# Small tables loaded from the last x chunk on, and a ring of weight slots widened by six for its last part, in an eight-core hybrid attention and retention step

### Which function is being tuned?

```
q_r = _rotary(zq_r.reshape(b, t, N_RET_HEADS, RET_KEY_DIM), pos)
k_r = _rotary(zk_r.reshape(b, t, N_RET_HEADS, RET_KEY_DIM), pos) * (RET_KEY_DIM ** -0.5)
...
merged = jax.nn.sigmoid(gate_a) * (o_a @ w_branch[:FOX_WIDTH]) + jax.nn.sigmoid(gate_b) * (o_b @ w_branch[FOX_WIDTH:])
...
return jnp.square(jax.nn.relu(h @ w_up)) @ w_down
```

### Which lines change?

First, POOL's loads of cosine, sine, the ten small tables and the first `table` no longer wait until all chunks are squared but until the last x chunk has landed. Second, six more ring slots, called `late`, are laid over the place of `wk` and `wv` and join the five from the first merge gate on (`U_GA[0]`). Units before `U_GA[0]` keep their slots. From there the slots go round in the order of the five ring slots and then `late` 2, 3, 4, 5, 0, 1. The first use of `late` 2 to 5 waits for the last value tile, that of `late` 0 and 1 (which lie over `wk`) for the last slab of the last keys. One semaphore counts the uses of all six `late` slots. Each unit's number of earlier uses of its slot replaces u // RING in the waits. No computing instruction is changed.

```
+LATE = 6
+_late = [(U_GA[0] + n) % RING for n in range(RING)] + [RING + n for n in (2, 3, 4, 5, 0, 1)]
+SLOT = [u % RING if u < U_GA[0] else _late[(u - U_GA[0]) % (RING + LATE)] for u in range(len(UNITS))]
+USE = [SLOT[:u].count(SLOT[u]) for u in range(len(UNITS))]
+SPENT = [USE[u] + 1 if SLOT[u] < RING else sum(1 for s in SLOT[:u + 1] if s >= RING) for u in range(len(UNITS))]
+LAST = [max((v for v in range(u) if SLOT[v] == SLOT[u]), default=-1) for u in range(len(UNITS))]
...
+    late_at = at[0]
     place("wk", [P, 2, DC, P], F32R); place("wv", [P, 2, DC, VW + HF], F32R)
+    late_end, at[0] = at[0], late_at
+    place("late", [P, LATE, D])
...
-    loaded, spent = sems("loaded", RING), sems("spent", RING)
+    loaded, spent = sems("loaded", RING + LATE), sems("spent", RING) + [sem("late_spent")] * LATE
...
     def ring(u):
-        return mem["ring"][:, slot_of(u), :]
+        s = slot_of(u)
+        return mem["ring"][:, s, :] if s < RING else mem["late"][:, s - RING, :]
...
         def load(u):
-            if u >= RING:
-                sp.wait_ge(spent[slot_of(u)], u // RING)
+            if USE[u]:
+                sp.wait_ge(spent[slot_of(u)], SPENT[LAST[u]])
+            elif slot_of(u) >= RING + 2:
+                sp.wait_ge(tile_done, len(TILE))
+            elif slot_of(u) >= RING:
+                sp.wait_ge(slab_done, K_DONE(PAIRS - 1, NS - 1))
...
     def _(pool):
-        pool.wait_ge(squared, DC)
+        pool.wait_ge(x_loaded[DC - 1], 16)
         for name in ("cos", "sin"):
```

More of the change, by code:

```diff
@@ L201, in b_sample @@
     return b_scores(i) + 2 + (GATES[i][1] - GATES[i][0]) * (i == HR - 1)
+LATE = 6
[4 more added lines that the diff above has]
+LAST = [max((v for v in range(u) if SLOT[v] == SLOT[u]), default=-1) for u in range(len(UNITS))]
 def slot_of(u):
-    return u % RING
+    return SLOT[u]
 def memory(nc):
@@ L288, in memory @@
     assert at[0] >= side
+    late_at = at[0]
     place("wk", [P, 2, DC, P], F32R); place("wv", [P, 2, DC, VW + HF], F32R)
+    late_end, at[0] = at[0], late_at
+    place("late", [P, LATE, D])
+    assert at[0] <= late_end
+    at[0] = late_end
     assert at[0] <= hf_end
@@ L386, in wait_loaded @@
     def wait_loaded(engine, u):
-        engine.wait_ge(loaded[slot_of(u)], 16 * (u // RING + 1))
+        engine.wait_ge(loaded[slot_of(u)], 16 * (USE[u] + 1))
     def wait_done(engine, u):
-        engine.wait_ge(spent[slot_of(u)], u // RING + 1)
+        engine.wait_ge(spent[slot_of(u)], SPENT[u])
     def wait_taken(engine, o):
@@ L976, in _ @@
         nc.vector.tensor_scalar(mem["tab_s"][:], mem["tab_s"][:], own_rt2, None, ALU.mult).then_inc(tables_scaled, 1)
-        dve.wait_ge(spent[slot_of(U_QR[-1])], U_QR[-1] // RING + 1)
+        wait_done(dve, U_QR[-1])
         nc.vector.tensor_tensor(mem["h_own"][:], mem["h_own"][:], rs_own.unsqueeze(1).broadcast_to([P, DC, M]), ALU.mult)\
```

### What did one profiled run look like?

One profiled execution on the slowest core, in us unless ns is written; L12 is line 12 of the kernel. 1 busy time (PEld: TensorE's weight loads), 2 busy tenths in 40 slices (PEclk: granted clock), 3 DMA queues, 4 the chain that ended last, 5 costly groups with the idle time before them and its releaser, 6 DMA issues.

```text
span 769.1 us, 13395 instructions; the slowest of 8 cores (765.6 to 769.1 us)
## 1 busy us (share of the span) xinstructions
PE 756.8 (98%) x5719; PEld 747.5 (97%) x5719; DVE 329.2 (43%) x677; ACT 206.2 (27%) x412; POOL 87.8 (11%) x103
## 2 busy tenths in 40 slices
PE   9989999999999999999999999999999999999996
PEld 9989999999999899999999999999999999999996
DVE  5855313245785353334555644555433134332011
ACT  6711101022322122222444433435223301111000
POOL 0343323320001022001101101011020000000000
PEclk9999999999999999999999999999999999999999
DMA  8781525163204782384012112110146698888983
GB/s 267 240 263 55 140 81 159 62 197 100 85 32 145 257 281 83 114 281 131 4 55 68 59 53 66 55 60 17 49 140 204 220 289 275 291 279 278 293 284 129
DMA packets 33435, 118.07 MB, mean 154 GB/s; under 512 B 4296, under 2 KB 4872, under 8 KB 33376
## 3 DMA queue, kind: packets, MB, share of 16 engines
q1 hardware_dynamic: 30384, 109.01, 43.8%
q0 software_dynamic: 2272, 6.26, 2.5%
q10 hardware_dynamic: 720, 1.95, 1.0%
HBM read 114.76 MB, written 2.43 MB: 152 GB/s over the span
## 4 chain that ended last, share of the span: by engine, by line
PE 93%; DMA 4%; DVE 2%; ACT 1%; SPq 0%; issue 0%; DVEq 0%
PE psum L1353 39%; PE psum L1370 22%; PE psum L1592 12%; PE psum L1507 7%; DMA ring<-in_w_ret 2%; PE psum L1660 2%; PE psum L1471 2%; PE psum L1649 2%; DMA x<-in_x_t 1%; DVE rs L905 1%; PE psum L1642 1%; PE psum L1598 1%; PE psum L1639 1%; PE psum L1537 1%; PE psum L1710 1%; PE psum L1732 0%
## 5 line engine op out<-in xcount | busy, mean ns | idle before, releaser
L1370 PE MATMUL psum<-h,wk 128*128 128x384 f32 (+1 forms) x576 | 97.5, 329 | 0.0
L1370 PEld LDWEIGHTS psum<-h,wk 128*128 128x128 f32 x576 | 96.7, 188 | 0.3
L1592 PE MATMUL psum<-wv,h 128*128 128x256 f32 (+1 forms) x768 | 95.6, 284 | 0.0
L1353 PE MATMUL psum<-h_own,ring 128*128 128x136 f32 x768 | 92.6, 279 | 2.7 <-DMA ring<-in_w_ret 2.7
L1353 PEld LDWEIGHTS psum<-h_own,ring 128*128 128x128 f32 x768 | 90.7, 190 | 3.5 <-DVE q_raw L944 3.1
L1592 PEld LDWEIGHTS psum<-wv,h 128*128 128x128 f32 x768 | 93.4, 188 | 0.0
L1370 PE MATMUL psum<-h,w_hi 128*128 128x384 f32 (+1 forms) x288 | 70.7, 329 | 0.0
L1353 PE MATMUL psum<-u,ring 128*128 128x136 f32 x512 | 59.6, 279 | 0.0
L1353 PEld LDWEIGHTS psum<-u,ring 128*128 128x128 f32 x512 | 59.5, 190 | 0.0
L1353 PE MATMUL psum<-h,ring 128*128 128x136 f32 x480 | 55.9, 279 | 0.0
L1353 PEld LDWEIGHTS psum<-h,ring 128*128 128x128 f32 x480 | 55.7, 190 | 0.0
(11 more groups left out here) (264 smaller groups left out, 1106.0 us busy)
## 6 DMA issues: line engine op xcount, KB each, us to landing
ring<-in_w_common SPq DMA_DIRECT2D x125, 512.0 KB, 4.9
ring<-in_w_ret SPq DMA_DIRECT2D x66, 512.0 KB, 5.4
x<-in_x_t SPq DMA_DIRECT2D x7, 544.0 KB, 11.1
hf<-in_x_rows SPq DMA_DIRECT2D x6, 576.0 KB, 4.3
table<-in_table POOLq DMA_DIRECT2D x4, 512.0 KB, 3.9
hf<-in_x_rows ACTq DMA_DIRECT2D x2, 576.0 KB, 6.5
ring<-in_w_ret SPq DMA_DIRECT2D x4, 256.0 KB, 9.2
cos<-in_cos POOLq DMA_DIRECT2D x1, 544.0 KB, 4.2
```

The source lines that it names most:

```text
L1353: last = mm(out, w[:, c * P:(c + 1) * P], rhs(c), start=start and c == 0, stop=stop and c == DC - 1)
L1370: last = mm(out, a[:, c, :], mem["h"][:, b, c, t0:t0 + w], start=(c == 0 and m == 0), stop=(c == DC - 1 and m == 2))
L1592: last = mm(bank(b, n), mem["h"][:, k, c, t * P:(t + 1) * P], mem["wv"][:, a, c, 0:n], start=(c == 0 and m == 0), stop=(c == DC - 1 and m ...
```

### How fast was the old version?

| what | value |
|---|---|
| time, median of 3 runs | 772.79 us (772.01 to 774.0) |
| the profiled execution: its time, its span | 770.93 us, 769.1 us (slowest core, core 0) |
| TensorE matmuls busy | 756.8 us, 98% |
| VectorE, ScalarE, POOL busy | 43%, 27%, 11% |
| DMA moved | 118.07 MB, mean 154 GB/s |
| DMA share on core 0, 500 to 564 us, 564 to 609, 609 to 646 | 0.12, 0.64, 0.90 |
| sizes: a ring unit, `table`, cosine, sine | 512.0 KB, 512.0 KB, 544.0 KB, 544.0 KB |
| sizes: the ten small tables together | 249 KB |

### What was expected?

TensorE, busy 98% of the span, was taken as the bound, so only its waits could be won. Earlier tables 1.9 us, six slots nothing: 772.79 - 1.9 = 770.9 us, own range 770.2 to 771.7, whole range 769.0 to 773.2.

### What happened to the run time?

Faster: a run takes 0.51% less time than it did.

The changed kernel takes 770.43 us (median of six runs, 769.71 to 771.03). The kernel before, run beside it, takes 773.69 us (six runs, 772.01 to 775.55). The ratio is 0.9949 [0.9935, 0.9963]: faster by 0.5%, 3.3 us by the medians.

The account below looks back on a forecast made before the run.

Parts of the forecast that it names:

- within 0.3%: Whole kernel: the change in time stays within 0.3%, 2.3 us, not told from no change; chance 0.49.
- Part one takes the whole stall: Retention queries: earlier tables remove all waiting for query weights, leaving 17.17 us from L1430 to L1441.
- The bytes fit: Before the queries: 4.51 MB of ring units and tables land by 34.7 to 38.2 us; query 3 needs its unit at 40.1.
- The DMA share: DMA engines around the queries: share near full from 25 to 35 us and lower from 40 on.
- Even sharing of two queues: Tables beside query loads: ring and POOL queues share the DMA engines evenly, the ring getting half until the tables are through.
- VectorE is not held up: Squares and remainders before L1430: POOL's earlier issues lie beside two-input work and cost VectorE nothing.
- L1430 starts where it did; L1441 near 49.5 and 52.5: Signs around the queries: L1430's start unchanged, L1441 starting near 49.5 us on core 0 and 52.5 on core 7.
- Part two at nothing: Tail: six more slots bring loads up to 11.1 us earlier but remove no wait; worth nothing.
- the value of the eight cores as they stand: Slowest core: each core's L1430 to L1441 time over 17.17 us removed, 769.1 to 767.2, gain 1.9 us.
- rival one: Queries and tail: full excess and more waiting in the timed runs is won, 3.2 us, to 769.6; chance 0.27.
- the wait did not move on: Rival, queries 0 to 3: tables fight with their units, half or all gain gone, 771.9 to 772.8 us; chance 0.20.
- POOL's issues did not slow VectorE: Rival, before L1430: thirteen POOL issues shut VectorE out, 5.1 us slower, 777.9 us; chance 0.08.

Follow-up runs that it names:

- i1: Only the tables' loads moved to the last x chunk's landing, five slots kept, against the kernel before: 817.24 us beside 810.23, no ratio.
- tables before x: Changed kernel with POOL's first wait for the fourth x chunk (number 3) instead of the last: 805.91 us (four runs), no ratio.
- slots alone: Changed kernel with POOL's first wait back at the last square, so only the six slots differ from before: 793.44 us beside 793.35, no ratio.
- tables alone: Kernel before with only POOL's first wait changed, to the last x chunk: 792.01 us, ratio 0.9996 to the kernel before.
- e runs: First follow-up set, with early tables only, six slots only and the whole change, against the kernel before: 792.01, 793.44 and 792.28 us.
- both again: The changed kernel itself, timed once more against the kernel before: 792.28 us, ratio 0.9987.

### Why was the prediction right or wrong?

It forecast 770.9 us and 770.43 was measured, but this nearness owes something to chance: the kernel before came out at 773.69 in the comparison, not 772.79. From 773.69 the same step would have given 771.8, outside the forecast's own range of 770.2 to 771.7. The difference was forecast as 1.9 us and measured as 3.3. I gave more chance to "within 0.3%" (0.49) than to "faster" (0.43), and faster it was. (From the shares as given these two are 0.50 and 0.42, which changes nothing.)

- *Part one takes the whole stall.* Right, and shown alone by i1: 17.15 us per core, forecast 17.17.
- *The bytes fit.* Right. The 4.51 MB were forecast to take 12.6 to 16.1 us from the landing of the last x chunk, and on core 0 the last of them was in after 13.2. The unit of query 3 had about 7 us to spare, more than the 1.9 of the low bound, since it did not have to wait for the last table.
- *The DMA share.* Right from 25 to 35 us (1.00); "lower from 40 on" was wrong (0.86 and 0.96): the query units alone, 0.524 MB every 1.85 us or 283 GB/s, nearly fill it.
- *Even sharing of two queues.* Not here. At first the ring had 96.0% and POOL's queue 1.3%, and from 30 us on POOL's had nearly all. The Trainium skill, "DMA: Bandwidth & Descriptors" (Queues, rings and completion order), tells of a round robin over queue rows packet by packet. In "tables before x" the trace agrees once POOL's first packets have come (52.7% beside 48.5%); from 26 to 30 us in the changed kernel it cannot be tested, because POOL's loads had not started, and from 30 us on it does not agree (91.9% beside 12.4%), though the unit of query 3 was still under way. Why is open. It cost nothing, because the units that POOL's queue then held up were wanted later still.
- *VectorE is not held up.* Right: 16.80 us from x chunk 4 to L1430 on every core with POOL's issues beside it, as without.
- *L1430 starts where it did; L1441 near 49.5 and 52.5.* Not by the clock time: cores 0 and 7 had 52.37 and 50.4. The arrival of x differs by some 3 us from one execution to the next, and I had taken the order of the cores in one profile for something fixed.
- *Part two at nothing.* Nearly: without the six slots some cores lose up to 2.0 us in the tail, 0.03 to 0.46 in the mean of a profile's eight. The margin of 7.4 over 7.1 us was rightly called thin, but from one core's row I took it as cover.
- *1.9 us, "the value of the eight cores as they stand".* This is the step that was mis-sized. I subtracted each core's excess in one execution and took the new maximum. But lateness of x and length of the stall are not tied to a core or to each other: "slots alone" has a core that is late and stalls for 3.7 us, and 51 of 106 full-clock cores of the kernel before are longer than the 769.1 from which I started. That execution also stalled less than others: its eight excesses have a mean of 1.6 us, the four full-clock cores of "slots alone" one of 2.0.

What stands in its place: the mean core gained 768.48 - 766.27 = 2.2 us, and the spread narrowed as well. The standard deviations of one core are 2.1 us before and 1.4 after. The largest of eight lies some 1.4 deviations above their mean if they scatter normally and independently: 771.5 before and 768.2 after, 3.3 us apart. That is an estimate, made with cores of the later runs, and both ends can be tested. The six runs after had a slowest core of 768.6 in the mean; before, 773.69 less the 1.83 outside the span is 771.9. So rival one, "the full excess is won, and more" (0.27, 769.6 us, a gain of 3.2), named the size better than my forecast, and probably the reason: that the timed runs lay 1.86 us above the profiled one because of more waiting of the same kinds. The stall of 3.7 us on a late core in "slots alone" speaks for it; it is not shown, as those timed runs left no trace. I had set it back because that one trace did not show it. Of the other rivals, the wait did not move on and POOL's issues did not slow VectorE.

### What carries over to other kernels?

When the metric is the slowest of eight cores, work out a stall's worth from its mean and its scatter over cores, and compare the profiled execution with the timed runs first: if it lies below all of them, its slowest core is too good a starting point. Bytes that are wanted soon belong in the stretch in which the DMA engines fall idle ahead of a stage that uses them fully; what counts is how many are left for that stage, and moving them earlier still gave nothing and held four of eight cores up by 0.2 to 1.2 us. A lead of a load that is only 0.3 us above the worst landing of one core is no cover on the others.

### What did the runs show of the hardware?

A load of POOL started late when SyncE's loads filled the DMA engines. Counted from cosine's issue, its first packet moved after 4.0 to 4.8 us on every core of the changed kernel and of "tables before x", and after 1.4 to 2.1 us in the kernel before, where SyncE's queue had run empty and the engines stood idle. This is core 0 of before from 31 to 33 us, where no other queue had packets:

```profile
q0 software_dynamic: 21, 0.09, 33.5%
```

In "tables alone" it was 1.5 to 4.1 us. What the 4 us are spent on is open. Once started, it shared evenly in "tables before x" and had nearly all of the engines in the changed kernel; cosine took 10.3 us to land in the one and 7.3 in the other.

The granted clock fell to 0.81, which is neither of TensorE's two levels (1.2 and 2.4 GHz), on many cores of the chip of the e runs. Core 0 of "both again" by stretches:

```profile
40.00:60.00 20.00, 20.00 (x141) 19.73 (x140) 14.16 (x30) 3.28 (x7) 11.32 (x7) 0.87 0.67 202
60.00:80.00 20.00, 20.00 (x122) 19.82 (x122) 6.14 (x12) 2.43 (x4) 7.67 (x7) 0.81 0.17 53
...
200.00:220.00 20.00, 20.00 (x130) 20.00 (x129) 14.36 (x18) 5.17 (x6) 0.00 (x0) 0.94 0.29 89
```

The stage from L1459 to the retention sums took 137.4 us there instead of 118.8. The Trainium skill, "TensorE: Matmul & The Clock Gate" (Part 1: The HAM clock gate), tells of a peak-current limit that takes a whole die to 13/16 of the clock once three of its cores run dense matmuls. The value agrees (0.8125), the extent does not: in the first comparison all eight cores of the changed kernel kept 0.995 to 0.999 in all six runs, in "slots alone" cores 0 and 1 had 0.960 as their mean and cores 2 and 3 of the same die 0.998, and in every execution the two cores of a pair (0 and 1, 2 and 3, and so on) had the same mean clock, to within 0.007.

On that chip the kernels with early tables kept the full clock on fewer cores: 40 of 224 (tables alone, both, tables before x), against 106 of 232 (before and slots alone). On the chip of i1 it was 20 of 72 (tables alone) against 24 of 56 (before). This would explain why each kind of core was about 2 us faster and the timed ratio was not. It is a difference seen and not a cause shown: whether TensorE's running through from 37 to 52 us brings the clock down was not tested.
